# Third and fourth lower weight parts taken by GpSimd at two edges, a sum of squares moved behind the turned tokens on ScalarE, and two zero matmuls fewer

## The diff under test

Four edits. GpSimd gets a function `edge_lower(n)`, which subtracts the lower parts of quarters 2 and 3 of a chunk; it is called for chunk 17 behind the first of the three DMAs, and for chunk 41 behind the third. VectorE no longer subtracts these two quarters at edges 0 and 2, and waits for their count of `lo_ready` late in the edge; at edge 1 it subtracts both as before. ScalarE at edge 0 sums the squares of half 0 of x (`pre_half(0, 0)`) no longer ahead of the first pairs of hT but behind `post_rsqrt(0, 1)`. And at the opening of the second MLP, behind edge 1, the second train of zeros has 3 matmuls where it had 5.

```diff
@@ gpsimd
+            def edge_lower(n):
+
+                for f in (2, 3):
+                    pool.wait_ge(hi_ready, 4 * (n - 1) + f + 1)
+                    pool.wait_ge(lo_ready, 4 * (n - 1) + f)
+                    hi, lo = (q.rearrange("p (k w) -> p k w", k=KD) for q in parts(n, f))
+                    nc.gpsimd.tensor_tensor(lo, quarter(n, f), hi.bitcast(F32), ALU.subtract).then_inc(lo_ready, 1)
+
             for i, src in enumerate((a["mlp_post_g"][0], a["mix_post_g"][1], a["mlp_post_g"][1])):
                 pool.wait_ge(x_ready, 2 * i + 2)
                 pool.dma_start(row[:, :], every(src)).then_inc(row_loaded, 16)
+                if i == 0:
+                    edge_lower(N_KV)
+            edge_lower(N_IN)
@@ tensor, mlp(layer)
-                keep_busy(7, (6, 5)[layer])
+                keep_busy(7, (6, 3)[layer])
@@ scalar, edge_to_next
-                pre_half(edge, 0)
+                if edge:
+                    pre_half(edge, 0)
...
                     post_rsqrt(edge, 1)
+                    pre_half(edge, 0)
                 take_half(turn, 1, bank + 2, gain)
@@ vector, edge_to_next
                 post_add(edge, 0)
-                split(n, 2, quarter(n, 2))
+                if edge == 1:
+                    split(n, 2, quarter(n, 2))
...
                 elif edge == 0:
-                    split(n, 3, quarter(n, 3))
                     post_mean(edge, 1)
...
                 if edge == 2:
-                    split(n, 3, quarter(n, 3))
                     pre_half(edge, 1)
                     normed_half(1)
...
                 if edge == 1:
                     split(n, 3, quarter(n, 3))
+                else:
+                    dve.wait_ge(lo_ready, split_count(n))
```

## The program it belongs to

```python
def first_block(x, ...):
    for layer in range(2):
        h = rms_norm(x, mix_pre_g[layer])
        if layer < 1:
            m = pool_mixer(h, pool_w[layer], pool_scale[layer])
        else:                                   # the first attention
            q = jnp.matmul(h, w_q[j])...
            o = stick_breaking_attention(q, k, v)
            m = jnp.matmul(o..., w_o[j])
        x = x + rms_norm(m, mix_post_g[layer])
        h = rms_norm(x, mlp_pre_g[layer])
        x = x + rms_norm(sq_relu_mlp(h, w_up[layer], w_down[layer]), mlp_post_g[layer])
        if layer == 0:
            kv = jnp.matmul(rms_norm(x, kv_norm_g), w_kv)...
    return x

def second_block(x, ...):
    hn = rms_norm_2(h, attn_norm_g[l])
    proj = jnp.einsum('bsd,de->bse', hn, w_in[l])     # into the second attention and a short convolution
    ...
    h = h + jnp.einsum('bse,ed->bsd', mix, w_out[l])
    y_ffn = hierarchical_moe(hn2, ...)                # 32 experts, two for each token
    h = h + y_ffn
```

## The kernel as it stood

| | us |
|---|---|
| median of 3 runs | 1082.89 |
| lowest, highest | 1081.24, 1084.31 |
| the profiled execution | 1081.73 |
| its span, first to last instruction | 1079.9 |
| TensorE busy | 927.9 |
| VectorE busy | 507.3 |
| ScalarE busy | 389.4 |
| GpSimd busy | 7.4 |

### Its profile

The page is one execution under the profiler, slowest core; times in us unless marked ns, Lnnn a source line. Parts: engine busy times, 40 slices in busy tenths (PEclk is TensorE's granted clock), DMA queues, the critical chain, the costliest instruction groups (busy, mean ns, idle before and its releaser), DMA issues.

```text
span 1079.9 us, 13829 instructions
## 1 busy us (share of the span) xinstructions
PE 927.9 (86%) x5440; PEld 675.7 (63%) x5440; DVE 507.3 (47%) x893; ACT 389.4 (36%) x709; POOL 7.4 (1%) x13
## 2 busy tenths in 40 slices
PE   8999999999999999999999999765674948575657
PEld 7888888789978888888788775223241414141321
DVE  5666666865768656667867852202020010102021
ACT  5555544764766445555655731000010000000000
POOL 1000000000000000000000000000000000000000
PEclk9999999999999999999999999988796888887879
DMA  9845464654233554646346899999999999999997
GB/s 354 302 165 224 165 223 156 210 195 161 79 120 134 188 202 158 223 166 212 107 147 254 307 370 389 427 428 428 428 428 429 426 428 428 428 429 427 429 421 281
DMA packets 71664, 309.86 MB, mean 287 GB/s; under 512 B 3136, under 2 KB 15552, under 8 KB 60608
## 3 DMA queue, kind: packets, MB, share of 16 engines
q1 hardware_dynamic: 71184, 307.61, 72.5%
q0 software_dynamic: 432, 1.57, 0.4%
HBM read 308.13 MB, written 1.05 MB: 286 GB/s over the span
## 4 chain that ended last, share of the span: by engine, by line
PE 70%; DMA 17%; DVE 6%; ACT 3%; issue 2%; SPq 1%; ACTq 0%; DVEq 0%
PE ps L798 19%; DMA ring<-in_w_exp_down 17%; PE ps L801 15%; PE ps L869 11%; PE ps L1299 6%; PE ps L1370 6%; PE ps L1269 6%; PE ps L1308 3%; SPq L737 1%; DVE ring_lo L2012 1%; PE ps L818 1%; DVE w_lo L1998 1%; PE ps L1048 1%; PE ps L1035 0%; DVE hT L1992 0%
## 5 line engine op out<-in xcount | busy, mean ns | idle before, releaser
L1998 DVE TENSOR_TENSOR w_lo<-ring,w_hi 128x1024 fp32r<-128x1024 f32 x156 | 189.4, 1222 | 50.3 <-ACT w_hi L1489 46.1
L1299 PE MATMUL ps<-ring,x 128*32 128x512 f32 x1016 | 130.9, 668 | 74.6 <-DMA ring<-in_w_exp_up 67.0
L1489 ACT ACTIVATE w_hi<-ring 128x1024 fp32r<-128x1024 f32 x158 | 166.2, 1056 | 62.9 <-PE ps L801 62.2
L1299 PEld LDWEIGHTS ps<-ring,x 128*32 128x32 f32 x1016 | 37.5, 121 | 158.2 <-issue 156.7
L869 PE MATMUL ps<-hT,w_hi 128*128 128x512 f32 x496 | 124.2, 392 | 0.8 <-DVE hT L1992 0.7
L1370 PE MATMUL ps<-ring,moe 128*32 128x512 f32 x480 | 68.6, 699 | 55.9 <-DMA ring<-in_w_exp_down 54.3
L869 PEld LDWEIGHTS ps<-hT,w_hi 128*128 128x128 f32 x496 | 89.8, 189 | 18.5 <-issue 1.1
L798 PE MATMUL ps<-w_hi,aT_lo 128*128 128x512 f32 x256 | 99.8, 390 | 0.0
L798 PE MATMUL ps<-w_hi,aT_hi 128*128 128x512 f32 x256 | 99.8, 390 | 0.0
L1370 PEld LDWEIGHTS ps<-ring,moe 128*32 128x32 f32 x480 | 18.8, 126 | 99.7 <-issue 93.8
L801 PEld LDWEIGHTS ps<-hT,w_lo 128*128 128x128 f32 x560 | 75.9, 190 | 4.8
(11 more groups left out here) (302 smaller groups left out, 1201.8 us busy)
## 6 DMA issues: line engine op xcount, KB each, us to landing
ring<-in_w_exp_gate SPq DMA_DIRECT2D x29, 2048.0 KB, 19.6
ring<-in_w_exp_up SPq DMA_DIRECT2D x29, 2048.0 KB, 20.4
ring<-in_w_exp_down SPq DMA_DIRECT2D x28, 2048.0 KB, 20.1
ring<-in_w_up SPq DMA_DIRECT2D x16, 2048.0 KB, 8.0
ring<-in_w_down SPq DMA_DIRECT2D x16, 2048.0 KB, 7.8
ring<-in_w_kv SPq DMA_DIRECT2D x4, 2048.0 KB, 10.9
ring<-in_w_in SPq DMA_DIRECT2D x3, 2048.0 KB, 8.2
ring<-in_w_in SPq DMA_DIRECT2D x12, 512.0 KB, 6.4
```

The lines of the kernel that those rows point to most:

```text
L1299: last = mm(wk(side)[q, :], xgT[:, k, q], weights, start=(k == 0), stop=(k == KD - 1))
L1489: fn(parts(n if edge else None, f)[0].rearrange("p (k w) -> p k w", k=KD), src, ACT.Copy).then_inc(hi_ready, 1)
L1998: ve.tensor_tensor(lo, src, hi.bitcast(F32), ALU.subtract).then_inc(lo_ready, 1)
```

## Timing with the edit

Run time stayed within half a per cent, up by 0.24%.

| | before | changed |
|---|---|---|
| median (us) | 1081.62, 8 runs | 1085.08, 8 runs |
| lowest, highest | 1081.24, 1084.31 | 1083.70, 1085.68 |
| the profiled execution | 1081.73 | 1085.57 |
| its span | 1079.9 | 1083.8 |

The changed kernel takes 1.0024 times as long (95% interval 1.0014 to 1.0033), about 2.6 us more. The means of the eight runs each, 1082.23 and 1084.93, lie 2.7 us apart, the medians 3.46. The forecast was 0.7 us less. What ran is nearest to the second form of the first rival, in which VectorE's small steps are held too, with a short fall of the clock on top. The prediction had given that rival 0.18; the forecast itself was wrong.

A forecast was written before the change was run, and what follows sets the result against it. TensorE was taken to bound the kernel ahead of the experts, with the engines feeding it at the edges. Gains of 0.51 and 0.13 us sum to 0.64, from 1082.89 to 1082.2 us; range 1080.9 to 1086.0.

The forecast's parts named there:

- the second form of the first rival: Edges 0 and 2: GpSimd also holds VectorE's small steps, h 2.1 us late; +2.2 us, 1085.1; chance 0.18.
- What bounds, and does a delay arrive?: Ahead of the experts TensorE sets the pace; a microsecond won or lost at an edge arrives at the end nearly whole.
- the third rival: At the experts: their stream is limited earlier by other loads, so the gain doesn't arrive; 1082.9; chance 0.07.
- the clock's row shows a fall ahead of slice 28: Sign in the changed kernel's profile, before the last slices, by which the prediction would call itself wrong; no size.
- Edge 0: Before half 1's transposes: first products 0.46 us earlier, second transposes 0.51 us earlier; the gain is 0.51 us.
- Edge 2, half 0: Between x and the mean: removing quarter 2's subtraction gains nothing, as the mean waits for ScalarE's squares anyway.
- Edge 2, half 1: Without quarter 3's subtraction h comes 0.9 us earlier, but TensorE can use only 0.13 us of it.
- The cost of GpSimd's reading: VectorE beside GpSimd's subtractions: no cost taken; bound of 2.37 us wherever VectorE works on two SBUF operands.
- Its first form: Edge 2: only h of half 0 is held by GpSimd, 1.5 us late; +0.7 us, 1083.6; chance 0.27.
- The clock: Edge 2: with h 2 us late, TensorE's clock halves for three or four quarters, 4 to 5 us; 1088; chance 0.06.
- ScalarE's move and the two zeros: Edge 0: moved squares let ScalarE write early pairs sooner, unpriced alone; edge 1: two zeros fewer gain 0.

The follow-up runs named there:

- e9: Changed kernel, but at edge 2 GpSimd waits for h of half 0 before quarter 3; mean and half 1's newton there in one-input form: 1080.94 us, ratio 0.9991.
- e5: Changed kernel with edge 2's subtractions back on VectorE and the mean of two sums in one-input form: 1081.34 us, ratio 0.9996.
- e8: Changed kernel, but at edge 2 GpSimd subtracts quarter 2 alone and VectorE quarter 3 in its old place: 1082.03 us, ratio 1.0001.
- e3: Changed kernel with newton's three steps and the mean reading one SBUF tensor each, the other operand a per-partition scalar: 1084.52 us, ratio 1.0025.
- e4: Changed kernel with 20 zeros in place of 11 ahead of the transposes of half 0 at edge 2: 1083.59 us, ratio 1.0022.
- e1: Changed kernel with edge 2's subtractions back on VectorE and five zeros at edge 1: 1081.92 us, ratio 1.0002.
- e2: Changed kernel with edge 0, ScalarE's order and the zeros as before, so only edge 2 is changed: 1084.91 us, ratio 1.0029.
- e7: Kernel before with only the second train of zeros at edge 1 cut from five matmuls to three: 1081.63 us, ratio 0.9995.
- e6: Kernel before with only ScalarE's squares of half 0 at edge 0 moved to their new place: 1081.74 us, ratio 0.9999.
- e10: Changed kernel, but at edge 2 GpSimd waits for h of half 0 before quarter 3; two-input steps stay: 1085.19 us, ratio 1.0024.

## Afterwards

### Why the prediction was wrong

**What bounds, and does a delay arrive?** Right. Edge 2 lost 2.72 us up to its second transposes and edge 0 lost 0.11; edge 0 began 0.23 us earlier, which leaves 2.60. It came out as 2.50 at the spare load and about 2.6 at the end. So a delay arrives, and in e9 a gain does too, 0.51 us at the spare load when edge 0's earlier begin is taken off; the third rival falls. Two readings of the earlier trace rows were off: the first slice under nine tenths of the clock is slice 27, not 28, and the lowest DMA slice before the experts is at two tenths (slice 11), not three. Neither changed anything. But "the clock's row shows a fall ahead of slice 28" was a poor sign to look for: a fall of 3.1 us hides in a slice of 27, and only windows cut to the wait show it.

**Edge 0.** The first products came 0.43 us earlier, for 0.46. The second transposes should have come 0.51 us earlier and came 0.11 later. The step that failed is the mean, held until GpSimd's end; without the hold e5 has 0.53. GpSimd's end had been put 3.65 us behind the first transposes (208.7) and came 4.44 behind them (209.26). Its first instruction started while VectorE's x ran, and in e8 such a one took 0.76 us more. The rival said 0.33 us of loss here and was dear by 0.2.

**Edge 2, half 0.** "Taking the subtraction out gives nothing" was right as far as it went: the mean starts 2.50 us behind the start of x, as before. The loss came from the same edit's other end.

**Edge 2, half 1.** The 0.13 us are there, but never by themselves. In the changed kernel and in e9 the second transposes follow the last products without a wait; in e9 they stand 5.54 us behind the first products, where it was 5.69. But in both kernels those first products come late.

**The cost of GpSimd's reading.** This is the failed step: "I take no cost, as the nearest row has none". The row that was near in time and place was not near in kind. The hT steps have one operand in SBUF, and they are still not held: beside GpSimd at edge 0 four take 1.11 us, as before. They are the same operation as the held mean, SCALAR_TENSOR_TENSOR, so the hold doesn't come with the operation. The small steps that were held have two operands in SBUF. For such steps the trace of before had no overlap with a subtraction on GpSimd; GpSimd's steps in the router last 0.19 us and are too short to tell. The text said as much in its next sentence, put one GpSimd instruction, 2.37 us, as the upper bound, and then gave weight to a row that couldn't speak on the case. The Trainium skill's page SBUF — State Buffer, under "Who interferes with whom", had the case exactly: two SBUF inputs against a reading GpSimd, the second one blocked. The traces agree: one-column steps took 1.26, 2.15 and 2.19 us, in each case until GpSimd's end within 0.02 us; the one-column steps in one-input form weren't held (0.20 and 0.21 us); and where VectorE came first, GpSimd paid 0.76 us. The Trainium skill's page SBUF — State Buffer excepts instructions in a two-port mode from its rule on one-input instructions; the prediction named that mode, but gave this rule without the exception. The held h of e3 would fit that, though no row shows an instruction's mode.

**Rival 1 in its second form.** Right in its mechanism and its place: newton due at 515.03, released at 517.1, h at 517.7; measured 514.95, 517.10 and 517.52. It said 2.1 us late at h with 1.9 left; measured were 2.00 at the first transposes, and without the fall of the clock (e4) 1.92 at the second ones. e1 and e2 put nearly the whole loss at edge 2. Its first form, in which h alone is held, is what e3 ran: 1.5 us late, h would end at 517.85, and it ended at 517.69. There too the fall of the clock came on top.

**The clock.** Right in its condition (h 2 us late) and in that it would fall, wrong in its length. The rival said three or four quarters at half the clock, 4 to 5 us. Measured were 3.1 us at 0.50, most of them spent on the transposes and the zeros, and a price of 0.75 to 0.80 us (e4). It had been set up as a case apart from the held steps; it follows from them here, and the price of the held steps should have carried it.

**ScalarE's move and the two zeros.** The two zeros are worth 0, as predicted (e7); the end of their train was read at 334.6, where the trace of before has 334.82, which changes nothing. The prediction gave the move no price of its own. It does nothing alone (e6); that the early products at edge 0 need it wasn't tried apart.

**What stays open.** Whether a GpSimd instruction that only writes would hold the same steps wasn't tried. Why h, alone among the one-input steps, was held in e3 is told only by the Trainium skill's page SBUF — State Buffer, not by a run. That a hold comes from the number of SBUF operands rests on pairs in which the operation changes too (e1 and e5, e10 and e9); what speaks against the operation is the hT steps.

### What to carry to other kernels

Before work moves to GpSimd, list the VectorE instructions that are due while it runs, by where their operands lie, and price each that reads two SBUF tensors, even one column wide, at the rest of the GpSimd instruction, and a wide one-input step, like h here, likewise; then follow what stands behind it in VectorE's queue, not only who reads its result. A row shows "no cost" only for steps of its own kind. The cures are cheap: give the second small operand as a number per partition (0.05 us dearer here), or start GpSimd's work by a semaphore in a stretch without such steps, and where the wait behind a train of zeros may grow, make the train longer: with 20 in place of 11 (e4) the clock stayed at 1.00.

### What was not expected of the hardware

- The hold doesn't go by size: 128x1 steps of 0.15 us took 1.25 to 2.20 us, ending with GpSimd's instruction.
- In e3 h, with one SBUF tensor in f32 and a number per partition, was held to within its own length of GpSimd's end (1.95 us instead of 0.75), while 128x1 steps of the same form were not.
- The hold works both ways: a GpSimd subtraction of 128x1024 takes 2.37 us alone and 3.13 when it starts 0.4 us behind VectorE's x.
- TensorE's granted clock fell to 0.50 for about 3 us behind 2.98 us of idle time; behind 2.56 us eight transposes still ran at full speed, and the fall came behind them. Behind 0.99 us (before, e4) it stayed at 1.00.
